# Last output projection and first unit of the last FFN in full precision, with merges turned later and mixing reordered

## The diff under test

The eight blocks of the last output projection and the two of the first unit of the last FFN are no longer rounded and split: TensorE multiplies the f32 activations (`turned`) with the f32 block where it landed, one matmul of 128 columns per block and chunk, each block of a pair in its own bank. Their landing rooms are therefore free only when the product is done. The residual additions of the projection come ahead of the low parts of later blocks. The rows of the token normalisation are loaded ahead of `g` 1 and no longer ahead of `wo` 4. Four further landing rooms open two units earlier. The merged tiles are transposed one pair later. In the mixing of both layers the pooling input has banks of its own, the rotary step of the keys comes behind the sums of the cross queries, and masking and copying the pooling input go from VectorE to GpSimd.

```diff
+PLAIN = [n for n, b in enumerate(BLOCKS) if b[0][0] == "mem" or b[0][:2] == ("wo", L - 1) or b[0][1:] == (2 * L - 1, 0)]
+
+
 def plain(n):
-    return BLOCKS[n][0][0] == "mem"
+    return n in PLAIN
...
-    unused = [i for i in range(n + 1, len(BLOCKS)) if plain(i)][:1]
-    return min([last] + [NO[i + NR - 1] for i in unused])
+    unused = [i for i in range(n + 1, len(BLOCKS)) if BLOCKS[i][0][0] == "mem"][:1]
+    tail = [NO[to] for upto, to in ((AT["wo", L - 1, 0], AT["br", L - 1, KC - 1]), (AT["wo", L - 1, 2], AT["u", 2 * L - 1, 1]),
+                                    (AT["g", 2 * L - 1, 0], AT["u", 2 * L - 1, 2])) if n < upto]
+    return min([last] + [NO[i + NR - 1] for i in unused] + tail)
...
-MORE = {AT["q", L - 1, 2]: 1, AT["gate", L - 1, 0]: 1, AT["wo", L - 1, 6]: 2, AT["g", 2 * L - 1, 4]: 2,
-        AT["g", 2 * L - 1, 5]: 2, AT["g", 2 * L - 1, 7]: 2}
+MORE = {AT["q", L - 1, 2]: 1, AT["gate", L - 1, 0]: 1, AT["wo", L - 1, 6]: 2, AT["g", 2 * L - 1, 2]: 2,
+        AT["g", 2 * L - 1, 3]: 2, AT["g", 2 * L - 1, 7]: 2}
...
+        out_bank = (3, 0, 6, 3)
+        XP_BANK = 6
+
+        def stream_bank(n):
+            key = BLOCKS[n][0]
+            return XP_BANK + key[2] if key[0] == "xp" else n % 2
...
-                if key == ("wo", L - 1, KC // 2):
+                if key == ("g", 2 * L - 1, 1):
...
-                if key == ("g", 2 * L - 1, 4):
+                if key == ("g", 2 * L - 1, 2):
...
-                if key == ("g", 2 * L - 1, 5):
+                if key == ("g", 2 * L - 1, 3):
...
+                pool.wait_ge(cache_in, (l + 1) * 80)
+                nxp = T - off_xp(l)
+                at0 = nxp - n2 - POOL_STATE
+                valid = cst[:, C_VALID + off_xp(l) + at0:C_VALID + off_xp(l) + at0 + POOL_STATE + np2]
+                for c in range(2):
+                    pool.wait_ge(xp_sum, 2 * l + c + 1)
+                    nc.gpsimd.tensor_tensor(xb[:, c, 0:POOL_STATE + np2], xp_at[c][:, at0:at0 + POOL_STATE + np2], valid, ALU.mult)
+                    nc.gpsimd.tensor_copy(xb[:, c, 2 * POOL_STATE + np2:2 * POOL_STATE + np2 + DEC_T],
+                                          xp_at[c][:, nxp - DEC_T:nxp]).then_inc(xp_in, 1)
...
-                    nc.scalar.activation(mgs[:, 2 * k:2 * k + 2, 0, 0:TOK], turned_pair(6 + k % 2), ACT.Copy).then_inc(mg_hi, 1)
+                    nc.scalar.activation(turned[:, 2 * k:2 * k + 2, :], turned_pair(6 + k % 2), ACT.Copy).then_inc(mg_hi, 1)
+                    act.drain().then_inc(bank_free[6 + k % 2], 1)
...
+                prep_after(AT["wo", l, 1])
                 prime(ACT.Sqrt)
-                for k in range(pairs):
-                    if k < pairs - 1:
-                        for i in range(2):
-                            prep_after(AT["wo", l, 2 * k + i])
-                prep_after(AT["wo", l, KC - 2])
+                prep_after(AT["wo", l, 3])
...
-                    nc.scalar.activation(xs[:, 2 * k:2 * k + 2, 0, T - TOK:T], turned_pair(4 + k % 2), ACT.Copy).then_inc(x_hi, 2)
+                    nc.scalar.activation(turned[:, 2 * k:2 * k + 2, :], turned_pair(4 + k), ACT.Copy).then_inc(y_copied, 1)
+                    nc.scalar.activation(xs[:, 2 * k:2 * k + 2, 0, T - TOK:T], turned_pair(4 + k), ACT.Copy).then_inc(x_hi, 2)
                 prep_after(AT["wo", l, KC - 1])
+                prep_after(AT["u", 2 * l + 1, 0])
...
-                    nc.scalar.activation(xp_at[c][:, 0:nxp], bank[AT["xp", l, c] % 2][:, nxp:2 * nxp], ACT.Copy).then_inc(half_copied, 1)
+                    nc.scalar.activation(xp_at[c][:, 0:nxp], bank[XP_BANK + c][:, nxp:2 * nxp], ACT.Copy).then_inc(half_copied, 1)
...
+            def out_residual(k, b, done):
+
+                xk = x_tok[0:TOK, pair_cols(k)]
+                two = [t.rearrange("p (s c) -> p s c", s=2) for t in (xk, xk)]
+                dve.wait_ge(x_tok_ready, 1)
+                dve.wait_ge(blk_done, done + 1)
+                nc.vector.tensor_tensor(two[0], two[1], psum[0:TOK, b:b + 2, 0:P], ALU.add).then_inc(added, 1)
+                freed(b)
+                dve.sem_inc(bank_free[b + 1], 1)
+                nc.vector.bn_stats(stats[0:TOK, k, :], xk).then_inc(stats_ready, 1)
...
-                def rest_of_merged(k):
-                    b = 6 + k % 2
-                    dve.wait_ge(mg_hi, l * KC + k + 1)
-                    nc.vector.tensor_tensor(mgs[:, 2 * k:2 * k + 2, 1, 0:TOK], turned_pair(b),
-                                            mgs[:, 2 * k:2 * k + 2, 0, 0:TOK].bitcast(F32), ALU.subtract).then_inc(mg_lo, 1)
-                    freed(b)
...
-                    if k > 0:
-                        rest_of_merged(k - 1)
-                rest_of_merged(pairs - 1)
-                prep_after(n)
                 for k in range(pairs):
-                    token_residual(0, k, out_bank[k], AT["wo", l, 2 * k + 1])
+                    out_residual(k, out_bank[k], AT["wo", l, 2 * k + 1])
...
-                    nc.vector.scalar_tensor_tensor(out=t, in0=bank[AT[key] % 2][:, 0:n], scalar=scale, in1=t,
+                    nc.vector.scalar_tensor_tensor(out=t, in0=bank[stream_bank(AT[key])][:, 0:n], scalar=scale, in1=t,
                                                    op0=ALU.mult, op1=ALU.add).then_inc(ready, 1)
 
                 if paired(n1):
                     add_half(rope_in[:, 0, 0:n1], ("k", l), n1, rope_raw)
                     add_half(vT[:, pad(l):pad(l) + n1], ("v", l), n1, v_raw)
-                prep_after(AT["k", l])
-                rope(0, n1, OFF1[l], [(kbuf[:, pad(l):pad(l) + n1 - DEC_T], slice(0, n1 - DEC_T)),
-                                      (kcs[:, WIN:WIN + DEC_T], slice(n1 - DEC_T, n1))])
                 prep_after(AT["v", l])
-                dve.wait_ge(cache_in, (l + 1) * 80)
                 nxp = T - off_xp(l)
-                at0 = nxp - n2 - POOL_STATE
                 for c in range(2):
                     add_half(xp_at[c][:, 0:nxp], ("xp", l, c), nxp, xp_sum)
-                    dve.drain()
-                    valid = cst[:, C_VALID + off_xp(l) + at0:C_VALID + off_xp(l) + at0 + POOL_STATE + np2]
-                    nc.vector.tensor_tensor(xb[:, c, 0:POOL_STATE + np2], xp_at[c][:, at0:at0 + POOL_STATE + np2], valid, ALU.mult)
-                    nc.vector.tensor_copy(xb[:, c, 2 * POOL_STATE + np2:2 * POOL_STATE + np2 + DEC_T],
-                                          xp_at[c][:, nxp - DEC_T:nxp]).then_inc(xp_in, 1)
+                    dve.wait_ge(xp_sum, 2 * l + c + 1)
+                    dve.sem_inc(bank_free[XP_BANK + c], 1)
                     prep_after(AT["xp", l, c])
...
+                dve.wait_ge(cache_in, (l + 1) * 80)
+                rope(0, n1, OFF1[l], [(kbuf[:, pad(l):pad(l) + n1 - DEC_T], slice(0, n1 - DEC_T)),
+                                      (kcs[:, WIN:WIN + DEC_T], slice(n1 - DEC_T, n1))])
...
 
+            def plain_pair(outs, first, c):
+
+                if c == 0:
+                    pe.wait_ge(*landed(first))
+                    pe.wait_ge(*landed(first + 1))
+                for i in range(2):
+                    last = nc.tensor.matmul(outs[i], turned[:, c, :], landing[ROOM[first + i]][:, c * P:(c + 1) * P],
+                                            start=c == 0, stop=c == KC - 1)
+                return last
...
+                    if j == 0:
+                        bank_read(2, 0)
                     if j >= 2:
                         pe.wait_ge(h_raw, fb * FC + j - 1)
+                    if j == 0:
+                        for c in range(KC):
+
+                            for k in {0: (0, 1), 2: (2,), 4: (3,)}.get(c, ()):
+                                pe.wait_ge(y_ready, k + 1)
+                                turn_pair(4 + k, y_tok[0:TOK, pair_cols(k)]).then_inc(y_turned, 1)
+                            pe.wait_ge(y_copied, c // 2 + 1)
+                            last = plain_pair((bank[0][0:TOK, 0:P], bank[2][0:TOK, P:2 * P]), AT["g", fb, 0], c)
+                        last.then_inc(blk_done, 2)
+                        continue
                     w = two_blocks(AT["g", fb, j])
                     for c in range(KC):
-                        if j == 0:
-
-                            for k in {0: (0, 1), 2: (2,), 4: (3,)}.get(c, ()):
-                                pe.wait_ge(y_ready, k + 1)
-                                turn_pair(4 + k % 2, y_tok[0:TOK, pair_cols(k)]).then_inc(y_turned, 1)
+                        if j == 1:
...
-                    if 0 < k < pairs - 1:
-                        turn_merged(k - 1)
+                    if k >= 2:
+                        turn_merged(k - 2)
 
                 def out_pair(k, chunks):
-                    w = two_blocks(AT["wo", l, 2 * k])
                     for c in chunks:
-                        pe.wait_ge(mg_lo, l * KC + c // 2 + 1)
-                        last = product(out_of(out_bank[k]), (mgs[:, c, 0, 0:TOK], mgs[:, c, 1, 0:TOK]), w(c), c == 0, c == KC - 1)
```

(42 more changed lines are left out.)

## The computation

```python
def _layer(x, ...):
    x = _layer_norm(ALPHA * x + 0.5 * _swiglu(x, ffn1_w_gate, ffn1_w_up, ffn1_w_down), ln1_g, ln1_b)
    h = x @ w_in
    xp, q, k, v, xq, gates = jnp.split(h, SPLITS, axis=-1)
    ...
    g = jax.nn.sigmoid(gates.reshape(b, s, N_BRANCH, D_MODEL))
    merged = (g[:, :, 0] * (y_pool @ w_br_pool)
              + g[:, :, 1] * (y_swa @ w_br_swa)
              + g[:, :, 2] * (y_x @ w_br_cross))
    x = _layer_norm(ALPHA * x + merged @ w_o, ln2_g, ln2_b)
    x = _layer_norm(ALPHA * x + 0.5 * _swiglu(x, ffn2_w_gate, ffn2_w_up, ffn2_w_down), ln3_g, ln3_b)
    return x, new_k, new_v, new_pool

def _swiglu(x, w_gate, w_up, w_down):
    return (jax.nn.silu(x @ w_gate) * (x @ w_up)) @ w_down
```

## The kernel as it stood

| | |
|---|---|
| time, median of 3 runs | 995.57 us (995.24 to 996.37) |
| the profiled execution's own time | 995.47 us |
| its span, slowest core (all cores 991.8 to 993.9) | 993.9 us |
| busy: PE, DVE, ACT, POOL | 951.0, 691.2, 548.3, 107.5 us |
| one low part of a block (DVE) / one rounding (ACT) | 1213 ns / 1034 ns, 370 of each |
| first branch product of the last layer starts | 844.46 us |
| last residual of the projection done: the statistics (DVE) | 875.56 us |
| first product of the last FFN starts | 879.73 us |
| last residual of the last FFN (DVE) | 986.46 us |

### One profiled run, no edit

How to read it: one execution, slowest core, us unless ns; L and a number is a source line. 1 busy time by engine, 2 the same in 40 slices (tenths; PEclk the granted TensorE clock), 3 DMA queues, 4 the chain that set the end, 5 groups by cost and what they waited for, 6 DMA issues and landing times.

```text
span 993.9 us, 20291 instructions; the slowest of 8 cores (991.8 to 993.9 us)
## 1 busy us (share of the span) xinstructions
PE 951.0 (96%) x6702; PEld 921.0 (93%) x6702; DVE 691.2 (70%) x1062; ACT 548.3 (55%) x942; POOL 107.5 (11%) x136
## 2 busy tenths in 40 slices
PE   5999999999999999999999999999999899879996
PEld 5999999999998999989999998999998789869996
DVE  4444444446677776988777778777777887888886
ACT  5434333333456675556566556656645667657773
POOL 0000000002450000062000034000013600000000
PEclk9999999999999999999999999999999999989999
DMA  8954444443385448547776866777774998789990
GB/s 252 332 175 149 142 145 131 145 141 126 114 253 165 148 136 190 174 136 241 226 223 212 246 188 191 231 220 224 218 233 119 294 293 286 241 295 330 326 332 21
DMA packets 61909, 204.77 MB, mean 206 GB/s; under 512 B 9648, under 2 KB 11056, under 8 KB 61536
## 3 DMA queue, kind: packets, MB, share of 16 engines
q1 hardware_dynamic: 61808, 203.48, 65.9%
HBM read 201.78 MB, written 1.80 MB: 205 GB/s over the span
## 4 chain that ended last, share of the span: by engine, by line
PE 85%; DVE 5%; issue 4%; DVEq 2%; ACT 2%; DMA 1%; SPq 0%; POOL 0%; ACTq 0%; POOLq 0%
PE psum L1463 28%; PE psum L1453 13%; PE psum L1454 12%; PE psum L1455 12%; PE psum L1465 11%; PE psum L1462 2%; DVE wl L965 2%; ACT wh L616 1%; PE psum L1786 1%; DMA x<-in_x 1%; PE psum L1643 1%; DVEq L969 1%; PE psum L1771 1%; PE psum L1645 1%; PE psum L1738 1%
## 5 line engine op out<-in xcount | busy, mean ns | idle before, releaser
L965 DVE TENSOR_TENSOR wl<-raw,wh 128x1024 fp32r<-128x1024 f32 (+1 forms) x370 | 445.6, 1213 | 175.6 <-ACT wh L616 170.2
L616 ACT ACTIVATE wh<-raw 128x1024 fp32r<-128x1024 f32 (+1 forms) x370 | 378.2, 1034 | 155.9 <-PE psum L1455 95.6
L1463 PE MATMUL psum<-xs,wh 128*128 128x400 f32 (+3 forms) x1040 | 308.9, 365 | 7.6 <-DVE xs L1197 4.2
L1465 PE MATMUL psum<-xs,wl 128*128 128x200 f32 (+3 forms) x910 | 230.1, 253 | 0.0
L1463 PEld LDWEIGHTS psum<-xs,wh 128*128 128x128 f32 x1040 | 188.9, 188 | 15.9 <-issue 15.0
L1465 PEld LDWEIGHTS psum<-xs,wl 128*128 128x128 f32 x910 | 173.5, 191 | 0.1
L1453 PE MATMUL psum<-xs,wh 128*128 128x326 f32 x368 | 117.0, 318 | 10.2 <-DVE xs L1418 10.2
L1454 PE MATMUL psum<-xs,wh 128*128 128x326 f32 x368 | 116.7, 317 | 0.0
L1455 PE MATMUL psum<-xs,wl 128*128 128x326 f32 x368 | 116.1, 315 | 0.0
L1463 PE MATMUL psum<-hs,wh 128*128 128x400 f32 x352 | 104.0, 366 | 0.0
L1465 PE MATMUL psum<-hs,wl 128*128 128x200 f32 x336 | 85.3, 254 | 0.0
(11 more groups left out here) (214 smaller groups left out, 1492.7 us busy)
## 6 DMA issues: line engine op xcount, KB each, us to landing
raw<-in_w SPq DMA_DIRECT2D x346, 512.0 KB, 5.0
raw<-in_w SPq DMA_DIRECT2D x32, 384.0 KB, 4.2
cst<-in_cst SPq DMA_DIRECT2D x1, 1363.0 KB, 15.6
x<-in_x SPq DMA_DIRECT2D x4, 326.0 KB, 8.5
norm_rows<-in_rows SPq DMA_DIRECT2D x2, 576.0 KB
raw<-in_w SPq DMA_DIRECT2D x8, 128.0 KB, 7.7
mem<-in_mem SPq DMA_DIRECT2D x2, 512.0 KB, 14.1
mks<-in_mks SPq DMA_DIRECT2D x2, 256.0 KB, 3.4
```

Source lines behind the costliest of these rows:

```text
L616: nc.scalar.activation(wh[:, slot(b), 0:cols], landing[ROOM[b]][:, 0:cols], ACT.Copy).then_inc(w_hi, 1)
L965: nc.vector.tensor_tensor(wl[:, slot(b), part], landing[ROOM[b]][:, part], wh[:, slot(b), part].bitcast(F32), ALU.subtract).then_inc(w_lo, 1)
L1463: out = nc.tensor.matmul(both, w[0], v, start=first, stop=last)
L1465: out = nc.tensor.matmul(bank[b][:, 0:n], w[1], v[:, 0, :], start=False, stop=False)
```

## Timing with the edit

About level: a run takes 0.5% more time than it did.

| | before | after |
|---|---|---|
| time, median | 995.4 us (994.83 to 996.37, 4 runs) | 1000.49 us (999.78 to 1001.07, 4 runs) |
| ratio | | 1.005, 95% interval 1.0038 to 1.0062 |
| the profiled execution's own time | 995.47 us | 999.78 us |
| its span, slowest core | 993.9 us (core 4) | 998.3 us (core 3) |
| low parts (DVE), roundings (ACT) | 370, 370 | 360, 360 |

A forecast was written before the change was run, and what follows sets the result against it. The prediction took the weight queue's permission to issue and the DVE's low parts to bind in turn, with the FFN at TensorE's pace. Sum: 995.6 - 10.5 - 1 - 2 = 982 us, range 975 to 989.

The forecast's parts named there:

- an earlier start of the last FFN: Through the last projection and normalisation: first FFN product near 868 to 870 us instead of 879.7, counted as 10.5 us.
- The queue gets its weights earlier: Last projection: with the normalisation rows loaded behind them, the projection weights arrive some 6 us earlier.
- Less DVE work shortens the branch products: Mostly ahead of the normalisation: ten blocks need no split, so about 12 us of DVE and 10 us of ACT work go.
- The plain projection costs 118 ns a product: Last projection: 64 plain products of 128 columns at 118 ns take 7.6 us, against about 11 us for split ones.
- The first FFN unit is about 1 us cheaper: First unit of the last FFN: its plain products give back about 1 us.
- The FFN keeps its gain, as it runs at TensorE's pace: Last FFN: TensorE, still full when DMA has ended, sets the pace; the gain stays if the queue has no new stall.
- The reordered mixing saves 2 us: Mixing stages of both layers: the new order saves some 2 us over two layers.
- The way to end slower, about 999 us: Held rooms stall DMA beyond the early start's gain, and moved rotary work delays sliding-window scores; slower overall was given 0.06.

## Afterwards

### Why the prediction was wrong

The prediction was 982 us, from an earlier start of the last FFN (10.5 us), a cheaper first unit (1 us) and a quicker mixing (2 us). Measured were 1000.49 us, against 995.4 before. The main cause of the slower result is the granted clock of TensorE: in all four runs of the changed kernel the slowest core had a mean clock of 0.967 to 0.971, against 0.991 and more in the profiled run before, and in its profiled run that is because four cores stood at 0.81 from about 887 us to the end of the last FFN. That made the stretch from the transpositions ahead of the branch products to the last residual 144.3 us long, where a core of the same run at 1.00 took 138.0: 6.3 us. The second cost is the new mixing, which ended 1.2 to 6.5 us later over the eight cores (3.4 us on the slowest). Together they are more than the 5 us or so that the tail saves at full clock. Undoing the mixing alone gave a kernel slightly faster than the one before (ratio 0.9973, interval 0.9954 to 0.9991, where the changed kernel beside it had 1.0015); its clock was partly back too (0.982 against 0.972 on cores 0 and 1), so this is not the price of the mixing alone.

The clock alone at 1.00 would hardly have made the kernel faster. In the four runs the slowest core with a mean clock of 0.985 or more took 994.0 to 995.0 us, where the slowest core of the profiled run before took 993.9: with the late mixing nothing was left of the gain. Against the forecast, the slowest core missed by three terms: the mixing (3.4 us later in place of 2 earlier: 5.4 us), the tail (142.0 us on this core before and 138.0 on the core at 1.00, so 4.0 us shorter in place of 11.5: 7.5 us) and the clock (6.3 us in place of nothing).

- **The queue gets its weights earlier: right, and worth little.** The wait of 6.6 us ahead of the normalisation rows is gone, and DMA moves 201 to 257 GB/s from 846 to 852 us instead of 85. But the plain blocks hold their landing rooms, and the queue now waits 10.5 us for plain products and 4.3 us for the branch products. DMA was not what ended last: TensorE ran on full for 15 us or more after it, before and after.
- **Less DVE work shortens the branch products: right.** From the first transposition to the last merged tile, core 4 took 19.7 us before (843.83 to the addition at 863.56) and 14.7 us after (846.27 to 860.99).
- **The plain projection costs 118 ns a product: this step failed, by nearly two.** The row that it rested on counts x128 for the value blocks of the memory, which are 64 products: each has two records, so 15.1 us are 236 ns a product. The projection's 64 products cost 219 ns each, 14.0 us and not 7.6. The count of those behind the last merge was off too: the forecast had 32 of them, 3.8 us, and they were 48, 10.5 us. From the last merged tile to the last statistic of the projection it took 13.2 us, where the split products took 12.0. From the transpositions to that statistic core 4 took 3.8 us less (31.73 to 27.95 us) instead of 10.5, and the first product of the last FFN started at 878.3 us there, not at 868 to 870. With the right price and count the sum would have been 10.5 - (10.5 - 3.8) = 3.8 us, as measured. The Trainium skill, "FP8 and Floating Point Precision", TensorE Precision Notes, counts four passes through the array for a true FP32 product. By that, 128 columns would be 4 x 128 / 2.4 GHz = 213 ns, an estimate; the trace agrees with 219.
- **The first FFN unit is about 1 us cheaper: right in size, by luck.** Core 4 at full clock took 109.8 us from the last statistic of the projection to the last residual (874.22 to 983.97), 110.9 before. But the 1 us was to come from the products, at the price of 118 ns: at 219 ns the unit's 16 plain products take 3.5 us, where 24 split ones at some 115 ns take 2.8 (an estimate from these rows). Where the 1.1 us came from is not shown; that two blocks fewer have to be rounded and split, work of 2.4 us for the DVE, fits it.
- **The FFN keeps its gain, as it runs at TensorE's pace: this step failed.** It took the pace itself as fixed, and put the clock at nothing without a reason. At 0.81 TensorE did 79 matmuls in 10 us, at 1.00 it did 87. Nor was the pace TensorE's alone: from 900 to 950 us at 1.00 it was busy for 48.0 of 50 us and did 389 matmuls, with the DMA share at 1.00 (335 GB/s); at 0.81 it was busy for 49.8 us and did 372. The Trainium skill, "TensorE: Matmul & The Clock Gate", Part 1, names a peak-current limiter that takes a die's clock to 13/16, which is 0.8125. The level agrees with the trace's 0.81; a whole die fell together in the profiled run (cores 0 to 3), but not always: in the second run of the changed kernel cores 0 and 1 had mean clocks of 0.989 and 0.985, cores 2 and 3 had 0.969 and 0.971.
- **The reordered mixing saves 2 us: wrong in sign.** Alone on the kernel before it cost 2.8 us on the slowest of four cores. It takes away a hole of TensorE of 2.1 us that ended at 775.7 us on core 4, and makes a longer one later. The first scores, the cross-attention scores of the sample tokens, need bank 2 of PSUM, which the rotary step of the keys frees, and on the DVE this step now stands behind two low parts, as the timeline of the DVE of the kernel after, core 4, shows:

```profile
785.00 2.87 DVE L986 TENSOR_TENSOR wl<-raw,wh 128x1024 fp32r<-128x1024 f32 x2
788.10 0.37 DVE L1249 TENSOR_TENSOR rope_tmp<-psum,cst 128x200 f32<-128x200 f32 x1 [0.23 <-issue]
788.38 0.36 DVE L1250 TENSOR_TENSOR rope_in<-rope_in,cst 128x200 f32<-128x200 f32 x1
```

  TensorE waits 3.83 us for that bank, until 788.92, and is then granted half its clock. Windows of core 4 (length, busy us and instructions of PE, PEld, DVE, ACT and POOL, granted clock, DMA share, GB/s), first before:

```profile
784.00:790.00 6.00, 5.68 (x52) 4.97 (x51) 5.82 (x11) 4.01 (x6) 5.53 (x6) 1.00 0.98 334
790.00:796.00 6.00, 5.36 (x42) 4.99 (x43) 5.34 (x13) 3.01 (x6) 5.33 (x8) 1.00 1.06 163
```

  and after:

```profile
784.00:790.00 6.00, 2.17 (x19) 1.19 (x17) 5.35 (x10) 1.46 (x3) 5.43 (x8) 0.83 1.09 330
790.00:796.00 6.00, 6.00 (x34) 6.00 (x34) 3.74 (x10) 1.79 (x4) 3.13 (x6) 0.61 0.88 164
```

  The same 12 us hold 53 matmuls instead of 94. With the rotary step alone moved back this wait was gone, but a wait of 2.2 us for the DVE's sum of the cross queries came up, and the half clock stayed behind it (0.60 from 790 to 796 us). That kernel had a ratio of 0.9992 (0.9977 to 1.0008) on a chip where the changed kernel did not run, and its transpositions started no earlier than in the changed kernel (844.6 to 848.2 us against 844.1 to 848.6). So the wait is seen, but that the rotary step is what makes the mixing slower is not shown. Between 774 and 790 us the DVE was busy for 13.7 of 16 us on core 4, before 14.3; that the reordering only chooses where TensorE waits for it fits both kernels.
- **The way to end slower, about 999 us: near in time, in part by luck.** It named rooms held too long and sliding-window scores delayed by the rotary step. The late step did cost a wait, of 3.8 us, but of the sample tokens' cross-attention scores, by way of the bank. The held rooms did not set the end, and the clock, which cost most, was not in it.

What starts the 0.81 in the last FFN is open. It was there in the changed kernel on both chips where that ran. With the old mixing it was there on one chip, on one pair of cores from about 910 us on and on two pairs for 4 to 7 us, and not on the other chip (four cores read). With the rotary step alone back it was there within 900 to 920 us on four cores. It was not there behind 920 us with two holes of 2.40 and 2.79 us at the start of the FFN, and with the first unit split again no pair was at 0.81 from 910 to 970 us. Neither of these two was faster for it (ratios 1.0051 and 1.0031, the changed kernel beside them 1.0015). That the holes at the start of the FFN, which the kernel before had at 885 and 889 us, kept its clock up fits these runs, but the kernel with the old mixing has none of the added holes either and kept 1.00 on most cores. The new mixing alone, on the kernel before, left the clock at 1.00 behind 900 us on the four cores read, so it does not carry the low clock by itself.

### What to carry to other kernels

Count the instructions of a row against the program before dividing its busy time: a plain f32 product is two records here, and 118 ns per record was 219 to 236 ns per product. If a step that frees a bank moves behind other work of its engine, look for every later user of that bank, not only for the consumer of its result. And where TensorE ends the kernel, compare the granted clock of the last stretch core by core: here the clock took back 6.3 us in a stretch where the change had saved about 5, while TensorE looked busier (49.83 of 50 us).

### What the runs showed of the hardware

- Between half and full there is a granted clock of 0.81. In the profiled run it set in within 4 us of the return to 1.00 on core 3 (1.00 from 884 to 887 us, 0.81 from 888 us) and lasted for some 100 us, while core 4 of the same program and time stayed at 1.00.
- Neighbouring cores share it in pairs: on the second chip the medians of cores 0 and 1 were both 0.972, of 4 and 5 both 0.970 in the changed kernel, and cores 2 and 3 were lower in every kernel, before included (0.966).
- On the second chip 0.81 also stood ahead of the projection, among the branch products (856 to 862 us, core 0 of the changed kernel), a stretch where the kernel before has holes on the first chip (0.32 of 2 us busy from 850 to 852 us, core 4).
- After holes of 1.0 and 3.8 us close together, TensorE was granted half its clock for about 7 us (0.50 from 788 to 794 us, core 4). By an estimate from these figures that is the work of some 3.5 us lost on top of the waits.
